# Two stages of a hybrid decoder layer in one program, with four buffers for the sample states

### What does this kernel compute?

```python
def decoder_layer(x, mem_k, mem_v, p, s5_state, ssm_state, conv_buf):
    mix, s5_re, s5_im, ssm, conv = hybrid_mixer(rmsnorm(x, p['norm_mix_w']), p, s5_state, ssm_state, conv_buf)
    x = x + mix
    x = x + memory_cross_attention(rmsnorm(x, p['norm_xa_w']), mem_k, mem_v, p)
    x = x + hier_moe(rmsnorm(x, p['norm_ffn_w']), p)
    return x, s5_re, s5_im, ssm, conv

def hybrid_mixer(xn, p, s5_state, ssm_state, conv_buf):
    ...
    h = xn @ p['w_in']
    u, z, xbc, dt = h[..., :o1], h[..., o1:o2], h[..., o2:o3], h[..., o3:]
    s5_out, s5_re, s5_im = s5_branch(u, ...)      # diagonal complex scan, then gelu and g * sigmoid(g @ glu_w + b), rmsnorm
    ...
    y, ssm = ssd_chunked(xs, dtf, a, bmat, cmat)  # the samples: ssd_recurrent, from a carried state (8, 16, 64, 128)
    y = (y + p['m2_d'].astype(f32)[:, None] * xs).reshape(bsz, seq, D_M2)
    m2_out = rmsnorm(y * jax.nn.silu(z.astype(f32)), p['m2_norm_w']).astype(xn.dtype)
    out = jnp.concatenate([s5_out, m2_out], axis=-1) @ p['w_out']
    return out, s5_re, s5_im, ssm, new_conv

def ssd_recurrent(x, dt, a, bmat, cmat, h0):
    def step(h, inp):
        xt, dtt, bt, ct = inp
        h = h * jnp.exp(dtt * a)[..., None, None] + jnp.einsum('bhp,bhn->bhpn', xt * dtt[..., None], bt)
        return h, jnp.einsum('bhpn,bhn->bhp', h, ct)
    ...
```

### Which lines change?

- The S5 scan and the state-space stage become one program: the S5 bodies turn into functions (`s5_sync`, `s5_tensor`, `s5_vector`, `s5_scalar`) that each engine calls first. Waits at single PSUM banks and results take the place of the meeting (the bodies' re-indentation is left out below).
- Sample states have four buffers; two lie where the weighted inputs `xw` were. Samples 0 to 3 are taken in turns 2 to 5, samples 4 to 7 behind the final state.
- The output projection begins at PSUM bank 2, and waits for the last value product's bank only when it comes to bank 0.
- In the attention-output stage the small product for the samples' slots moves behind block 4; in the expert stage `slots` of the next pair stands ahead of `down` of this one.
- A Sqrt activation of one column is put ahead of the final norm's squares.

```diff
-                    b = (2 * i + o) % 8
+                    b = (first_bank + 2 * i + o) % 8
+                    if b == 0 and at_bank_0:
+                        pe.wait_ge(*at_bank_0)
...
-                sp.wait_ge(raw_stored.sem, raw_stored.at(64))
...
-        Signal.stage()
...
-        hs = work[:, 2048:4096].rearrange("p (s k n) -> p s k n", s=2, n=P)
+        hs = [w.rearrange("p (k n) -> p k n", n=P) for w in (
+            work[:, 2048:3072], work[:, 3072:4096], S[:, 2048:3072], S[:, 3072:4096])]
+        IN_TURNS = 4
...
+                state_in(0)
+                state_in(1)
                 load_through(sp, 31)
+                sp.wait_ge(st_done.sem, st_done.at(4))
+                state_in(2)
+                state_in(3)
                 load_through(sp, 32)
+                state_out(0)
+                state_out(1)
+                state_in(4)
+                state_out(2)
+                state_in(5)
+                state_out(3)
+                state_in(6)
                 load_through(sp, 33)
+                state_in(7)
...
             def _(pe):
+                s5_tensor(pe)
+                pe.wait_ge(keys_tr_taken.sem, keys_tr_taken.at(8))
                 for n in range(4):
                     c, j = n // 2, n % 2
+                    if n == 2:
+                        pe.wait_ge(y_taken.sem, y_taken.at(8))
+                    elif n == 3:
+                        pe.wait_ge(s5_trt.sem, s5_trt.at(1))
...
-                    if n >= 2:
+                    if 2 <= n < 2 + IN_TURNS:
                         bc_rows(n - 2)
...
-                bc_rows(6)
-                glu_block(pe, 2)
-                bc_rows(7)
-                for o in range(3, 8):
+                for o in range(2, 8):
+                    if IN_TURNS + o - 2 < TS:
+                        bc_rows(IN_TURNS + o - 2)
                     glu_block(pe, o)
...
-                pe.wait_ge(kv_taken.sem, kv_first + 32)
...
-                project_pe(pe, "w_out", h)
+                project_pe(pe, "w_out", h, first_bank=2, at_bank_0=(kv_taken.sem, kv_first + 32))
...
-                    if n >= 2:
+                    if 2 <= n < 2 + IN_TURNS:
                         sample(n - 2)
...
-                sample(6)
-                sample(7)
+                for b in range(IN_TURNS, TS):
+                    sample(b)
...
+                    if o == 7:
+                        act.wait_ge(carried_out[2].sem, carried_out[2].at(32))
...
-                pe.wait_ge(eye_ready.sem, eye_ready.at(5))
-                nc.tensor.matmul(ps[:, 7, 504:504 + TS], pick_s, pick_s[:, CAP:SLOTS], start=True, stop=True).then_inc(
-                    ss_done.sem, ss_done.up())
...
+                    if k == 4:
+                        pe.wait_ge(eye_ready.sem, eye_ready.at(5))
+                        nc.tensor.matmul(ps[:, 7, 504:504 + TS], pick_s, pick_s[:, CAP:SLOTS], start=True,
+                                         stop=True).then_inc(ss_done.sem, ss_done.up())
...
+                    slots(0)
                     for p in range(PAIRS):
-                        slots(p)
                         gate_up(p)
...
+                        if p + 1 < PAIRS:
+                            slots(p + 1)
                         down(p)
...
+                nc.scalar.activation(y_warm, eps_c[:, 0:1], ACT.Sqrt, scale=1.0 / D, bias=eps_c[:, 0:1])
```

More of the change, by code:

```diff
@@ L333, in project_pe, with project_take @@
                 slab_used.n += n
-        def project_take(eng, name, take, first_slab=0, count=None):
+        def project_take(eng, name, take, first_slab=0, count=None, first_bank=0):
             first, n = G[name]
@@ new lines, in s5_sync @@
+        def s5_sync(sp):
+            for q in (2, 3, 5, 6, 7):
+                put_turned(sp, q)
+            load_through(sp, 30)
+            sp.wait_ge(s5_trt.sem, s5_trt.at(3))
+            for i, (name, sname) in enumerate((("p_s5_re", "s_s5_re"), ("p_s5_im", "s_s5_im"))):
+                sp.dma_start(O[name][0, 0].rearrange("(t a) n -> t (a n)", a=2),
+                             srow_out[0:32, i, :]).then_inc(raw_stored.sem, raw_stored.up(16))
+                sp.dma_start(
+      O[sname][0].rearrange("(a b) (t g) n -> (b t) a (g n)", a=2, g=2),
@@ new lines, in s5_sync, with s5_tensor, transpose_keys, inputs @@
+      srow_out[:, 2 + 2 * i:4 + 2 * i, :]).then_inc(raw_stored.sem, raw_stored.up(16))
+        def s5_tensor(pe):
+            def transpose_keys(s):
+                pe.wait_ge(kv_taken.sem, kv_first + 2 * s + 2)
+                if s >= 1:
+                    pe.wait_ge(keys_tr_taken.sem, keys_tr_taken.at(s))
+                for j in range(2):
+                    for a in range(2):
+                        mm = nc.tensor.transpose(ps[:, 2, j * 256 + a * P:j * 256 + (a + 1) * P],
+                                                 V[:, a, s * 256 + j * P:s * 256 + (j + 1) * P], ident[:, :])
+                mm.then_inc(keys_tr.sem, keys_tr.up())
+            def inputs(p):
+                if p:
+                    pe.wait_ge(bu_taken.sem, bu_taken.at(2 * p))
+                    if p == 4:
+                        pe.wait_ge(turned_in[1].sem, turned_in[1].at(160))
+                for i in range(2):
+                    for t in (2 * p, 2 * p + 1):
+                        q, r = t // 4, 32 * ((t + 2 * i) % 4)
+                        src = turned(q) if i else u[:, q, :]
+                        mm = nc.tensor.matmul(ps[:, 3 + 2 * (t % 2) + i, 0:T], BT[r:r + 32, i, q, :],
+                                              src[r:r + 32, :], start=True, stop=True, tile_position=(r, 0))
+                mm.then_inc(bu_done.sem, bu_done.up())
+            def outputs(q):
+                pe.wait_ge(state_ready.sem, state_ready.at(4 * q + 4))
+                if q:
+                    pe.wait_ge(y_taken.sem, y_taken.at(q))
+                for i in range(2):
+                    for t in range(4 * q, 4 * q + 4):
+                        r = 32 * (t % 4)
+                        mm = nc.tensor.matmul(ps[r:r + 32, 7, 0:T], CT[:, i, q, r:r + 32], hb[:, t % HB, i, :],
+                                              start=(i == 0), stop=(i == 1), tile_position=(0, r))
+                mm.then_inc(y_done.sem, y_done.up())
+            inputs(0)
+            for p in range(NT // 2):
+                for c in range(3):
+                    kv_chunk(pe, 3 * p + c)
+                    j = 3 * p + c - 4
+                    if j >= 0 and j % 4 == 0 and j // 4 < 8:
+                        transpose_keys(j // 4)
+                    if c == 0 and p and p % 2 == 0:
+                        outputs(p // 2 - 1)
+                    if c == 1 and p < NT // 2 - 1:
+                        inputs(p + 1)
+            for j in range(48, S5_CHUNKS):
+                kv_chunk(pe, j)
+            outputs(NT // 4 - 1)
+            pe.wait_ge(state_copied.sem, state_copied.at(4 * NT))
+            pe.wait_ge(bu_taken.sem, bu_taken.at(NT))
+            for i in range(2):
+                mm = nc.tensor.transpose(ps[0:32, 3, i * P:(i + 1) * P], s5p[:, TURN + i, :], ident[:, :])
+            mm.then_inc(s5_tr.sem, s5_tr.up())
+            for i in range(2):
+                for a in range(2):
+                    mm = nc.tensor.transpose(
+                        ps[:, 4 + i, a * P:(a + 1) * P],
+                        s5h[:, i, 4 * a:4 * a + 4, :].rearrange("p b t -> p (b t)"), ident[:, :])
+                mm.then_inc(s5_tr.sem, s5_tr.up())
+        def s5_vector(dve):
+            st = stepper(dve, "dve")
+            v = nc.vector
+            tt, stt = v.tensor_tensor, v.scalar_tensor_tensor
+            by_cos, by_sin = pr[:, 0:2], pr[:, 2:4]
+            every_b = lambda j, n: s5p[:, j, :].unsqueeze(1).to_broadcast([P, n, 32])
+            both = lambda x: x.rearrange("p i b t -> p (i b) t")
+            square = lambda a: a.rearrange("p (a b) -> p a b", a=16)
+            def angle_sum(t):
+                hi = turns[:, t, 16:32].unsqueeze(2).to_broadcast([P, 16, 16])
+                lo = turns[:, t, 0:16].unsqueeze(1).to_broadcast([P, 16, 16])
+                tt(square(angle[:, t % 2, :]), hi, lo, ALU.add).then_inc(angle_ready.sem, angle_ready.up())
+            def sine(t):
+                dve.wait_ge(half_ready.sem, half_ready.at(3 * t + 3))
+                tt(W[:, t % 2, 1, :], half_sin, half_cos, ALU.mult).then_inc(rot_ready.sem, rot_ready.up())
+                if t + 2 < NT:
+                    angle_sum(t + 2)
+            angle_sum(0)
+            angle_sum(1)
+            tt(both(carried), both(s5h[:, :, :, :]), every_b(AR, 16), ALU.mult)
+            tt(carried_b[:, 0], s5h[:, 1], every_b(NAI, 8), ALU.mult)
+            st(tt(carried_b[:, 1], s5h[:, 0], every_b(AI, 8), ALU.mult))
+            st(tt(both(carried), both(carried), both(carried_b), ALU.add))
+            sine(0)
+            for t in range(NT):
+                q, p = t // 4, t // 2
```

(172 more changed lines are left out.)

202 lines of the change are left out of this document (5 added, 197 removed).

### What did one profiled run look like?

How to read it: one execution, slowest core, us unless ns; L and a number is a source line. 1 busy time by engine, 2 the same in 40 slices (tenths; PEclk the granted TensorE clock), 3 DMA queues, 4 the chain that set the end, 5 groups by cost and what they waited for, 6 DMA issues and landing times. The chain is left out here.

```text
span 1570.1 us, 20682 instructions
## 1 busy us (share of the span) xinstructions
PE 1484.5 (95%) x8088; PEld 1042.3 (66%) x8096; DVE 688.7 (44%) x1831; ACT 381.7 (24%) x1008; POOL 78.4 (5%) x129
## 2 busy tenths in 40 slices
PE   7999998999989799999999699969999999999996
PEld 4888886777778678888886387754544454445433
DVE  3546418999956760000445101131433333333436
ACT  3010103444432431111112111132222222222214
POOL 1110100000000020010000000010000000000001
PEclk9999999999999999999999799979999999999998
DMA  9744454344342757444657946318999999999991
GB/s 263 241 148 142 126 173 132 121 146 157 121 156 97 232 168 267 160 137 131 214 215 256 365 136 243 133 55 362 412 402 399 408 408 395 407 408 407 394 423 75
DMA packets 204847, 378.31 MB, mean 241 GB/s; under 512 B 25315, under 2 KB 159759, under 8 KB 179778
## 3 DMA queue, kind: packets, MB, share of 16 engines
q1 hardware_dynamic: 200090, 372.75, 65.3%
q10 hardware_dynamic: 4664, 4.28, 0.8%
HBM read 364.49 MB, written 11.54 MB: 239 GB/s over the span
## 5 line engine op out<-in xcount | busy, mean ns | idle before, releaser
L934 PE MATMUL ps<-ring,M 128*128 128x256 f32 x1024 | 231.7, 384 | 0.0
L2463 PE MATMUL ps<-ring,M 128*64 128x512 f32 x1024 | 223.3, 594 | 0.4 <-ACT M L2624 0.4
L934 PEld LDWEIGHTS ps<-ring,M 128*128 128x128 f32 x1024 | 192.8, 191 | 34.0 <-issue 8.8
L642 PE MATMUL ps<-X,ring 128*128 128x264 f32 x896 | 204.7, 390 | 0.0
L642 PEld LDWEIGHTS ps<-X,ring 128*128 128x128 f32 x896 | 170.5, 192 | 29.4 <-issue 0.4
L2463 PEld LDWEIGHTS ps<-ring,M 128*64 128x64 f32 x1024 | 72.1, 137 | 137.8 <-issue 137.0
L1875 PE MATMUL ps<-X,ring 128*128 128x264 f32 x512 | 117.7, 386 | 1.6 <-PEq L1245 1.6
L2316 PE MATMUL ps<-X,ring 128*128 128x264 f32 x512 | 118.5, 391 | 0.0
L320 PE MATMUL ps<-SH,ring 128*128 128x264 f32 x512 | 114.2, 386 | 1.3 <-ACT M L947 1.3
L2521 PE MATMUL ps<-SH,M 128*64 128x512 f32 x512 | 113.4, 595 | 1.3 <-DVE XT L2901 1.3
L2316 PEld LDWEIGHTS ps<-X,ring 128*128 128x128 f32 x512 | 97.1, 192 | 19.2 <-issue 1.7
(11 more groups left out here) (493 smaller groups left out, 1606.8 us busy)
## 6 DMA issues: line engine op xcount, KB each, us to landing
SH<-in_moe_w_down SPq DMA_DIRECT2D x32, 2048.0 KB, 12.4
ring<-in_moe_w_gate SPq DMA_DIRECT2D x64, 1024.0 KB, 12.3
ring<-in_moe_w_up SPq DMA_DIRECT2D x64, 1024.0 KB, 14.2
ring<-in_w_in SPq DMA_DIRECT2D x14, 2048.0 KB, 8.3
ring<-in_xa_wk SPq DMA_DIRECT2D x8, 2048.0 KB, 9.1
ring<-in_xa_wv SPq DMA_DIRECT2D x8, 2048.0 KB, 9.0
ring<-in_w_out SPq DMA_DIRECT2D x8, 2048.0 KB, 8.6
ring<-in_xa_wq SPq DMA_DIRECT2D x8, 2048.0 KB, 8.2
```

The source lines that it names most:

```text
L642: mm = nc.tensor.matmul(ps[:, n % 4, 0:T], w[:, d, o * P:(o + 1) * P], xn[:, d, :], start=(d == 0), stop=(d == KB - 1))
L934: mm = nc.tensor.matmul(ps[:, kv_bank(s), a * 256:(a + 1) * 256], memT[:, k, a * P:(a + 1) * P], w[:, k, :], start=(k == 0), stop=(k == KB ...
L2463: mm = nc.tensor.matmul(ps[64 * e:64 * e + 64, 0, :], xg[:, p % 3, k, e, :], gate_up_unit(e, half)[:, :, k % 8, :], start=(k == 0), stop=( ...
```

### How long did it take before?

| what | before |
|---|---|
| time, median of 3 | 1572.99 us |
| the profiled execution: its time / its span | 1573.09 us / 1570.1 us |
| TensorE busy, share of the span | 1484.5 us, 95% |
| VectorE / ScalarE / GpSimd busy | 44% / 24% / 5% |
| last TensorE work of the S5 stage, start; first of the state-space stage | 453.71 us; 458.82 us |
| first norm sum (L1411), start | 571.25 us |
| GpSimd's sums of the state-space branch, L1438, start and length | 563.86 us, 6.29 us |
| output projection (L320), start | 587.64 us |
| attention-output stage, first product (L2304), start | 897.39 us |
| expert stage, one pair of experts on the chain of waits | 31.2 us (1098.77 to 1129.97 us) |

### What was expected?

TensorE was taken to bound the kernel, so only its idle time could go: 11.6 us in the state-space stage, 1.8 us in attention-output and 0.2 us from the Square-root table, together 13.6 us, giving 1559.4 us, range 1553.5 to 1566.5.

### Faster or slower?

The kernel now needs 1.2% less time.

The changed kernel takes 1553.92 us (median of 4 runs, 1553.42 to 1555.33) where the kernel before took 1573.67 us beside it (4 runs): ratio 0.9875, 95% interval 0.9864 to 0.9887, so 19.75 us are gone. The profiled execution after took 1555.33 us, the longest of its four, with a span of 1553.2 us; the two profiles are 16.9 us apart in span, and only that much can be followed in the traces.

What follows compares the result with a forecast made beforehand.

Steps and rivals of the forecast that it cites:

- TensorE is what bounds the kernel and only its idle time can go: Whole kernel: TensorE is busy 95% of the span, and none of its own work goes away, only idle time.
- Of 18.6 us of idle time in that stage, 11.6 us were to go: State-space stage: of TensorE's 18.6 us idle time, 11.6 us go after new waits and hand-overs are taken off.
- the 1.5 us put down for hand-overs: State-space stage: another 1.5 us lost in hand-overs, taken off the gain.
- Waits for sigmoids queued behind sample states in flight go with four buffers: Gate blocks: of 6.6 us waiting for ScalarE's sigmoids, all that came from queuing behind sample states in flight goes.
- VectorE's masks keep about 2.5 of 6.2 us of wait: Head products: about 2.5 of 6.2 us stays, as turns 2 to 5 still carry a 4.0 us sample each on VectorE.
- The four samples in a row make TensorE wait about 3 us for the first norm sum: Behind the final state: four samples, 16 us, precede squares and GpSimd's sums, so TensorE waits an estimated 3 us.
- The output projection's 1.3 us wait: Before the output projection: TensorE's wait of 1.3 us should go whole.
- In the attention-output stage 1.8 of 5.3 us were to go: Attention-output stage: of TensorE's 5.3 us wait for GpSimd's table, only the 1.8 us behind GpSimd's start at 895.55 us go.
- In the expert stage the moved slots products give nothing: Expert stage: TensorE hardly waits, so moving the slots products gains nothing.
- The Square-root table early gives about 0.2 us: Final norm: the Square-root table gives perhaps 0.2 us.

### Why was the prediction right?

The kernel was forecast to end at 1559.4 us, between 1553.5 and 1566.5, and ended at 1553.92 us: the direction and the range held, and the gain of 19.75 us was half as large again as the 13.6 us forecast. The time lies only 0.4 us inside the lower end of the range, and it got so low through gains that the sum put at nothing (the clock, the order of the slots products); that the range held is in part luck.

The main cause is the stretch from the last S5 transposes to the output projection, which went from 134.15 to 120.96 us, 13.2 of the 16.9 us between the two profiles' spans. Two parts carry it, and a third gives some back.

- One program for both stages. The boundary cost 4.5 us of gap and 2.3 us of slow work behind it, 6.8 us. With the boundary alone put back into the changed kernel, all of this returned; 5.1 us of it were left at the output projection (126.05 us for the stretch), and the kernel took 1560.17 us. With two buffers and the old division of samples instead, and all else of the change in it, the stretch took 126.21 us, 7.9 us less than in the kernel before. To 0.2 us that is the boundary's 6.8 us, shorter waits for sigmoids (5.6 instead of 6.6 us), and 0.3 us at the output projection, whose new order of banks was not tried alone.
- Four sample-state buffers. With the one program and the old division, going from two to four buffers took the stretch from 126.21 to 118.41 us, 7.8 us, and the kernel from 1561.51 to 1554.13 us.
- The new division of samples then made the stretch 120.96 us, 2.6 us more. 1.6 us of these are a fall of the clock to 0.83 between 520 and 530 us; the changed kernel with the boundary put back has the same division and ran at 1.00 there.

What made the boundary that long is seen only in part. TensorE's last product of the S5 stage ended at 454.31 us, SyncE was issuing the stores of the S5 states until 456.93 us and then, by its code, waited until they had landed, and all engines went on at 458.8 us. The boundary that was put back has the same wait. What a meeting costs without such a wait no run shows.

Point by point:

- TensorE is what bounds the kernel and only its idle time can go. The first half held in every stage looked at. The second failed: TensorE's busy time fell by 5.7 us for the same products. In the gap of 4.5 us at the boundary the granted clock fell to 0.50, the 1.2 GHz level, and the work behind it took 5.37 us where it now takes 3.07 us. The boundary so cost 6.8 us, not the 4.5 us that the wait shows; with the boundary put back, the gap, the half clock and the 6.8 us by the first head products all returned.
- Of 18.6 us of idle time in that stage, 11.6 us were to go. 10.7 us went (18.6 to 7.9 us), and 2.6 us of busy time make up the measured 13.2 us. The clock gave 2.3 us at the boundary and 1.5 us in the third gate block (5.23 to 3.73 us), and took 1.6 us between 520 and 530 us; 0.4 us are not accounted for. That 10.7 comes so near to 11.6 us is in part luck: more was left of the waits for masks and before the output projection than forecast (1.9 and 0.7 us), and the 1.5 us put down for hand-overs have no line among the waits.
- Waits for sigmoids queued behind sample states in flight go with four buffers: right. The 5.3 us wait before the third gate block is gone. With two buffers and the old division in the one program it came back as 4.81 us, behind a decay that waited for its state's load.
- VectorE's masks keep about 2.5 of 6.2 us of wait: 4.4 us stayed.
- The four samples in a row make TensorE wait about 3 us for the first norm sum: 2.9 us, but in another place, 2.51 us of them before the last gate block, for sigmoids behind ScalarE's squares, and 0.37 us at the sum. What was not seen is that the division of samples pays for nothing: with six samples in the turns and four buffers, the stretch is 118.41 us, 2.55 us shorter, and the kernel takes 1554.13 us against 1553.92 us, no difference that these runs can measure.
- The output projection's 1.3 us wait: 0.7 us of it stayed, now for VectorE's last normed block.
- In the attention-output stage 1.8 of 5.3 us were to go, since GpSimd starts its table only at 895.55 us. These 1.8 us did leave TensorE's path: it now starts with GpSimd (883.31 and 883.29 us), where it started 1.8 us behind it (897.40 and 895.55 us). But the gap before its first large product went only from 5.43 us (892.08 to 897.51 us) to 4.94 us (878.37 to 883.31 us), because the meeting itself came later: 4.9 us after TensorE's last product of the attention stage instead of 3.5 us. What the step left out is SyncE. Its last issue of a load of the output weights ends at 895.12 us before and at 882.86 us after, and the engines go on 0.4 us behind it in all seven profiles, while TensorE stops 3.5 to 6.3 us ahead of the meeting. No run moved that issue. The half microsecond left was given back behind the gap: the first 96 large products ran at a granted clock of 0.50 from 883.3 to 888.0 us, where before 897.4 to 902.0 us had 0.67, and took 24.14 instead of 22.97 us.
- In the expert stage the moved slots products give nothing, since TensorE hardly waits. This step failed. The stage went from 495.3 to 491.9 us, and with the old place put back it took 495.7 us and the kernel 1558.93 us. A pair takes 31.20 us with the five small bfloat16 products between the float32 down and gate products, and 30.94 us with them behind the bfloat16 gather products, with no wait in the profile in either. So the order of the products costs time that no wait shows. That the change of number type on TensorE costs the 0.26 us is only argued: with these products in a third place, between float32 gate and up products and bfloat16 scatter products, TensorE was busy for 30.99 us of a pair, nearer to the new place (30.88 us) than to the old one (31.14 us), but a new wait of 0.77 us made the pair 31.76 us long and the kernel 1572.61 us.
- The Square-root table early gives about 0.2 us: about 0.1 us. Before, the table load of 1.28 us (1559.42 to 1560.70 us) ran while VectorE still reduced the sums to 1560.58 us; now the root follows its reduction by 0.04 us (1543.03 to 1543.07 us) instead of 0.14 us. The Trainium skill ("ScalarE: Activation LUTs", section "What ACT_TABLE_LOAD costs") gives the load 1283 ns and puts 1380 ns of drain beside it; the trace agrees with the load, and no drain is to be seen on either side of it: the load starts 0.02 us after the operation ahead of it ends, and the root starts 0.02 us after the load ends.

Left open: the attention stage, to the first large product behind it, is 1.8 us shorter in the changed kernel (192.3 against 194.1 us), though nothing in the stage was changed, and 192.3 to 192.6 us long in all five variants of it. 0.5 us of that is the gap at its end, and in the rest the clock comes back sooner after the waits for the memory cache (0.95 in the stretch from 867.6 to 873.3 us, 0.72 over the same work from 880.2 to 885.9 us before). Why was not tried. About 3 us of the 19.75 us lie outside this pair of profiles, of which the later was the longest run of its kernel.

### What carries over to other kernels?

A boundary between programs costs the busiest engine the gap and then the work that it does at the lower clock behind the gap; count both, look what the last engine to arrive was doing (here SyncE, with stores and loads), and let waits at single banks and results take the place of the meeting. When an engine with a fixed order serves both a stream of loads and the critical path, look for a short task queued behind a task whose load is in flight: more buffers help there, and dividing the work another way may add nothing. The wait lines don't show everything: compare the period of a repeated group as well, since an order of small products can cost time with no wait at all.

### What was not expected of the hardware?

Nearly all pairs of the expert stage are steady to 0.01 us in the traces, so that a difference of 0.26 us in 31 us is plain there: 31.20 us with the slots products between float32 products, 30.94 us behind bfloat16 ones, at a granted clock of 1.00 in both. From the first down product to the first product of the next group it takes 7.02 us when bfloat16 products follow and 6.91 us when float32 products follow.

The clock's fall after short waits is not the same from one program to the next. In the changed kernel it was 0.83 between 520 and 530 us, and one gate block took 5.13 us, where the same block took 3.83 us with the boundary put back; there, and with six samples in the turns, it was 1.00 over nearly the same work. Even the same stage differs: of two programs that differ from the changed kernel only in the later expert stage, one has the fall at the same place (0.83, 5.18 us) and the other has 1.00 there and a slow block later instead (5.35 us for the last gate block, where the changed kernel took 3.83 us). What decides it stays open.
